# A hybrid mLSTM and forgetting-attention layer: x transposed by TensorE, first loads requested at once, several steps re-timed

### What is the reference?

```python
h = rmsnorm(x, norm_mix_pre)
proj = h @ w_in                                  # (B,S,8208)
q_m, k_m, v_m, i_m, f_m, o_m, q_f, k_f, v_f, f_f, g_a, g_b = split(proj)
log_i = softcap(i_m + b_ml_i); log_f = log_sigmoid(softcap(f_m + b_ml_f))
h_a = mlstm_chunkwise(q_m, k_m, v_m, log_i, log_f)      # 4 heads, matrix state C, n
h_a = rmsnorm(h_a, ml_head_norm) * sigmoid(o_m)
y_a = h_a @ w_branch_a
h_b = forgetting_attention(q_f, k_f, v_f, log_sigmoid(f_f + b_fox_f))   # 8 heads, causal
y_b = h_b @ w_branch_b
merged = sigmoid(g_a + b_gate_a) * y_a + sigmoid(g_b + b_gate_b) * y_b
x = x + rmsnorm(merged @ w_out, norm_mix_post)
h = rmsnorm(x, norm_ffn_pre)
u = causal_dwconv(h @ w_up, conv_w, conv_b)      # width 3
a, g = split(u)
x = x + rmsnorm((gelu(g) * a) @ w_down, norm_ffn_post)
```

### Which lines change?

Blocks of x are transposed by eight TensorE transposes into PSUM and one VectorE copy. The first eight blocks of x get a buffer each, and six weight staging buffers stand ready, so that all these loads are requested up front, in the order x0, x1, w0, w1, x2 to x7, w2 to w5. In the loop an own block's state updates use other PSUM banks, and both updates and the state's scaled copies stand together; `gates_slot2` comes one block later; the key projection of a block that only feeds the state moves ahead of the updates; `gates_fox` and `fox_bias` are spread over the last blocks. In the attention the product with v lags two steps, and the edge row uses the accumulators' banks. The first merge weights are loaded and cast within the last head. In the output projection the scaling and residual lag one block. The next tile's scaling and transposes move from the up-projection's last step to behind the down-projection's blocks.

```diff
+        ce = Carver(0, 34)
+        xin0 = xin + [ce("xe%d" % i, [D], F32) for i in range(4)]
+        wst += [ce("wst%d" % i, [4, 512], F32) for i in (4, 5)]
...
         def A_T(b):
             xsb = xs[b % 2]
             buf, dst = xnT(b * P, P)
-            dma_T(dst, xsb.ap, [xsb], [(buf.u, b)], "trA%d" % (b % 2))
+            tb_ = (TB, RB[0])[b % 2] if b < 8 else TB
+            pb = bank(tb_).bitcast(BF16)
+
+            def f(e):
+                ins = None
+                for kc in range(KC):
+                    ins = e.transpose(pb[:, kc * P:(kc + 1) * P], xsb.ap[:, kc * P:(kc + 1) * P], ident_b.ap)
+                return ins
+            pg.add("pe", f, reads=[xsb, ident_b], writes=[bank_u[tb_]])
+            pg.add("dve", lambda e: e.tensor_copy(out=dst, in_=pb.rearrange("p (a b) -> p a b", a=KC)),
+                   reads=[bank_u[tb_]], writes=[(buf.u, b)])
...
             def upd(c, p):
+                ub, nb0, nc0 = ((SB1, SB0)[p], MB, 324) if own(c) else (RB[p], SB0, 0)
...
-            for b in range(4):
-                A_load(b)
-            pg.add("dve", lambda e: e.tensor_copy(out=Wg.ap, in_=Wgf.ap), reads=[Wgf], writes=[Wg])
+            for it in ("x0", "x1", "w0", "w1", "x2", "x3", "x4", "x5", "x6", "x7", "w2", "w3", "w4", "w5"):
+                (A_load if it[0] == "x" else W_load)(int(it[1:]))
...
+            for b in range(2, 8):
                 if b < 7:
-                    A_sc(b + 1)
+                    A_sq(b + 1)
+                A_sc(b)
+                K_proj(b - 2)
                 A_T(b)
-                if b < 6:
-                    A_sq(b + 2)
-                if b:
-                    A_G(b - 1)
+                A_G(b - 1)
             A_G(7)
             gates_slot(0)
...
                 if own(c):
+                    gs = G_all()
                     num_mm(c)
+                elif own(cn):
+                    upd(c, 0)
+                    upd(c, 1)
+                    gs = G_all()
                 else:
+                    if cn > 5:
+                        K_proj(cn)
+                    else:
+                        V_proj(cn, 0)
                     upd(c, 0)
                     upd(c, 1)
                     if cn == 8:
                         state_step(8)
...
+                    gs = G_all()
...
-                if gs is not None:
-                    gates_slot2(gs)
+                if late is not None:
+                    gates_slot2(late)
+                gs2 = gs
...
-                if ip == 21:
-                    gates_fox()
+                if ip == 22:
+                    fox_ops = captured([gates_fox, fox_bias])
+                if fox_ops:
+                    n_ = -(-len(fox_ops) // max(1, 30 - ip))
+                    for a_, k_ in fox_ops[:n_]:
+                        pg.add(*a_, **k_)
+                    fox_ops = fox_ops[n_:]
...
             def e_qk(h):
-                bk = nextpj()
+                bk = ACC[1][0]
             def e_pv(h):
-                bk = nextpj()
+                bk = ACC[0][0]
...
+            LAG = 2
+            for n in range(nst + LAG):
...
+                    if hl == 7 and nl == 8:
+                        wd_load(0)
+                    if hl == 7 and nl == 40:
+                        wd_cast(0)
                     softm(n)
-                if n >= 1:
-                    tr_ = pv(n - 1)
+                if n >= LAG:
+                    pv(n - LAG)
...
-            wd_load(0)
-            wd_cast(0)
...
-            for n in range(NEXT + 2):
-                en_ = n - 3 if 3 <= n <= 7 else -1
+            for n in range(NEXT + 3):
+                en_ = n - 4 if 4 <= n <= 8 else -1
...
                     rms_rstd(cs, 1.0 / D)
+                eb = n - 1
+                if 0 <= eb < NEXT:
+                    p0, cs = (4, 6, 0, 2)[eb % 4], 66 + eb
+                    pr = bank(p0, 2)
                     tm = tmpd[eb % 2]
...
                 for w in range(NFC + 2):
                     if w < NFC:
                         S0(w, gn + w)
-                    if w == NFC - 1:
-                        E1(ti + 1)
...
+                    E1(ti + 1, ((0, 1), (2,), (3,), ())[ib])
                     cs = 66 + eb
```

More of the change, by code:

```diff
@@ L444, in build_program, with xbuf, wbuf @@
         LOAD_AT = {b: j for j, b in enumerate(range(12, 18), 6)}
+        def xbuf(b):
+            return xin0[b] if b < 8 else xin[b % 4]
         def A_load(b):
             if b < NB:
-                pg.add("sp", lambda e: e.dma_start(out=xin[b % 4].ap, in_=x_d[b * P:(b + 1) * P, :]),
-                       writes=[xin[b % 4]], dma="xin%d" % (b % 4))
+                xg = xbuf(b)
+                pg.add("sp", lambda e: e.dma_start(out=xg.ap, in_=x_d[b * P:(b + 1) * P, :]),
+                       writes=[xg], dma="xin%d" % (b if b < 8 else b % 4))
+        def wbuf(j):
+            return j if j < 6 else j % 4
         def W_load(j):
-            pg.add("sp", lambda e: e.dma_start(out=wst[j % 4].ap.rearrange("p a b -> p (a b)"), in_=wm_d[j, :, :]),
-                   writes=[wst[j % 4]], dma="wst%d" % (j % 4))
+            wb = wst[wbuf(j)]
+            pg.add("sp", lambda e: e.dma_start(out=wb.ap.rearrange("p a b -> p (a b)"), in_=wm_d[j, :, :]),
+                   writes=[wb], dma="wst%d" % wbuf(j))
         def W_cast(j):
             ch, hf = PIECES[j]
+            wb = wst[wbuf(j)]
             dst = Wm.ap[:, 4 * hf:4 * hf + 4, ch * 512:(ch + 1) * 512]
             if CAST_ENG[j] == "act":
-                pg.add("act", lambda e: e.activation(out=dst, in_=wst[j % 4].ap, func=AF.Copy),
-                       reads=[wst[j % 4]], writes=[(Wm.u, (ch, hf))])
-            else:
-                pg.add(CAST_ENG[j], lambda e: e.tensor_copy(out=dst, in_=wst[j % 4].ap),
-                       reads=[wst[j % 4]], writes=[(Wm.u, (ch, hf))])
+                pg.add("act", lambda e: e.activation(out=dst, in_=wb.ap, func=AF.Copy),
+                       reads=[wb], writes=[(Wm.u, (ch, hf))])
+            else:
+                pg.add(CAST_ENG[j], lambda e: e.tensor_copy(out=dst, in_=wb.ap),
+                       reads=[wb], writes=[(Wm.u, (ch, hf))])
         def Wd_(ch):
@@ L470, in A_sq @@
                 return
-            xg = xin[b % 4]
+            xg = xbuf(b)
             pg.add("act", lambda e: e.activation(out=jk.ap, in_=xg.ap, func=AF.Square, accum_out=ssq.ap[:, b:b + 1]),
@@ L478, in A_sc @@
                 return
-            xg, xsb = xin[b % 4], xs[b % 2]
+            xg, xsb = xbuf(b), xs[b % 2]
             pg.add("dve", lambda e: e.scalar_tensor_tensor(
@@ L486, in A_sc @@
                 W_load(LOAD_AT[b])
-            if b < 4 or b > 7:
+            if b > 7:
                 A_load(b + 4)
-            if b == 3:
-                for j in range(4):
-                    W_load(j)
         def A_T(b):
@@ L576, in build_program @@
             Wv = cw("Wv", [KC, P], BF16)
-            kT = [cw("kT%d" % i, [NB * P], BF16) for i in range(2)]
-            vx = [cw("vx%d" % i, [NB, 129], BF16) for i in range(2)]
+            kT1 = cw("kT1", [NB * P], BF16)
+            vx1 = cw("vx1", [NB, 129], BF16)
             qT = [cw("qT%d" % i, [TEXT], BF16) for i in range(2)]
+            kT = [cw("kT0", [NB * P], BF16), kT1]
+            vx = [cw("vx0", [NB, 129], BF16), vx1]
             pT = [cw("pT%d" % i, [512], BF16) for i in range(6)]
@@ L803, in f @@
                         h = 2 * p + i
-                        e.matmul(bank(RB[p])[:, i * 256:(i + 1) * 256], lhsT=k_.ap[:, h, :], rhs=v_.ap[:, h, :],
+                        e.matmul(bank(ub)[:, i * 256:(i + 1) * 256], lhsT=k_.ap[:, h, :], rhs=v_.ap[:, h, :],
                                  start=True, stop=True)
-                        ins = e.matmul(bank(SB0)[:, h:h + 1], lhsT=k_.ap[:, h, :], rhs=wkb.ap[:, c, h:h + 1],
+                        ins = e.matmul(bank(nb0)[:, nc0 + h:nc0 + h + 1], lhsT=k_.ap[:, h, :], rhs=wkb.ap[:, c, h:h + 1],
                                        start=True, stop=True)
@@ L809, in upd @@
                 pg.add("pe", f, reads=[k_, (wkb.u, c // 8)] + [(v_.u, 2 * p + i) for i in range(2)],
-                       writes=[bank_u[RB[p]], bank_u[SB0]])
+                       writes=[bank_u[ub], bank_u[nb0]])
                 for i in range(2):
                     h = 2 * p + i
-                    stt(S_.ap[:, h, :], S_.ap[:, h, :], a_t.ap[:, c, h:h + 1], bank(RB[p])[:, i * 256:(i + 1) * 256],
-                        ALU.mult, ALU.add, [bank_u[RB[p]], (a_t.u, c // 8), (S_.u, h)], [(S_.u, h)])
+                    stt(S_.ap[:, h, :], S_.ap[:, h, :], a_t.ap[:, c, h:h + 1], bank(ub)[:, i * 256:(i + 1) * 256],
+                        ALU.mult, ALU.add, [bank_u[ub], (a_t.u, c // 8), (S_.u, h)], [(S_.u, h)])
                 if p == 1:
                     tt(Ntmp.ap, N_.ap, a_t.ap[:, c, :], ALU.mult, [N_, (a_t.u, c // 8)], [Ntmp])
-                    tt(N_.ap, Ntmp.ap, bank(SB0)[:, 0:4], ALU.add, [Ntmp, bank_u[SB0]],
```

(134 more changed lines are left out.)

10 lines of the change are left out of this document (1 added, 9 removed).

### What does the profiler show before the change?

The page is one execution under the profiler, slowest core; times in us unless marked ns, Lnnn a source line. Parts: engine busy times, 40 slices in busy tenths (PEclk is TensorE's granted clock), DMA queues, the critical chain, the costliest instruction groups (busy, mean ns, idle before and its releaser), DMA issues.

```text
span 1899.3 us, 36289 instructions; the slowest of 8 cores (1884.5 to 1899.3 us)
## 1 busy us (share of the span) xinstructions
PE 1662.6 (88%) x12336; PEld 911.8 (48%) x12336; DVE 826.4 (44%) x1573; ACT 902.5 (48%) x1710; POOL 514.1 (27%) x614
## 2 busy tenths in 40 slices
PE   0467888898999999999998699999779898998998
PEld 0233444444666766766766344444335343443443
DVE  1255346446343343333342132333567377285582
ACT  2334566455166666666668321223455155163361
POOL 1012044244011111111111132332543243343343
PEclk9999999999999999999999799999989899999999
DMA  6675265260621131130210511214545144142331
GB/s 194 165 205 145 67 112 101 56 100 29 112 43 19 32 43 18 32 43 16 35 32 11 138 63 72 90 45 148 157 147 200 55 156 133 67 169 87 122 112 45
DMA packets 135875, 171.62 MB, mean 90 GB/s; under 512 B 106640, under 2 KB 108944, under 8 KB 126480
## 3 DMA queue, kind: packets, MB, share of 16 engines
q1 hardware_dynamic: 112224, 142.89, 25.0%
q0 software_dynamic: 23040, 25.69, 9.4%
q10 hardware_dynamic: 432, 0.72, 0.2%
HBM read 160.63 MB, written 30.15 MB: 100 GB/s over the span
## 4 chain that ended last, share of the span: by engine, by line
PE 73%; DVE 6%; issue 6%; ACT 5%; DMA 4%; POOL 4%; SPq 1%; ACTq 0%; DVEq 0%; POOLq 0%
PE psum L385 45%; PE psum L1026 9%; PE psum L1577 7%; PE psum L1167 6%; PE psum L1498 5%; DMA arena<-arena 3%; DVE arena L507 2%; ACT arena L1147 2%; ACT arena L515 1%; DVE arena L1404 1%; POOL arena L355 1%; DVE arena L504 1%; DVE arena L480 1%; DVE arena L1531 1%; POOL arena L1409 1%
## 5 line engine op out<-in xcount | busy, mean ns | idle before, releaser
L385 PE MATMUL psum<-arena 128*128 128x512 bf16 (+3 forms) x6932 | 1149.9, 312 | 140.3 <-DMA arena<-arena 78.4
L385 PEld LDWEIGHTS psum<-arena 128*128 128x128 bf16 x6932 | 553.7, 99 | 591.9 <-issue 181.6
L1147 ACT ACTIVATE arena<-psum,arena 128x512 bf16<-128x512 f32 (+1 forms) x576 | 370.8, 651 | 199.8 <-PE psum L385 189.4
L1531 DVE SCALAR_TENSOR_TENSOR arena<-psum,arena 128x511 f32<-128x511 f32 x352 | 254.8, 746 | 45.7 <-POOL arena L1520 15.5
L1026 PE MATMUL psum<-arena 128*128 128x512 bf16 (+2 forms) x896 | 226.3, 358 | 10.5 <-DVE arena L1003 8.4
L1003 DVE CAST arena<-psum 128x512 bf16<-128x512 f32 (+2 forms) x176 | 113.4, 648 | 277.1 <-PE psum L1026 154.0
L1167 PE MATMUL psum<-arena 128*128 128x129 bf16 x2112 | 214.9, 221 | 8.2 <-POOL arena L1152 7.4
L1167 PEld LDWEIGHTS psum<-arena 128*128 128x128 bf16 x2112 | 155.9, 98 | 84.1 <-issue 17.5
L1577 PE MATMUL psum<-arena 128*128 128x512 bf16 x704 | 159.2, 389 | 26.1 <-DVE arena L1531 24.3
L1152 POOL TENSOR_TENSOR arena<-arena 128x128 bf16<-128x128 bf16 x128 | 58.0, 457 | 372.9 <-ACT arena L1147 371.3
L1546 POOL TENSOR_TENSOR arena<-arena 128x512 bf16<-128x512 f32 x88 | 114.1, 1296 | 136.9 <-ACT arena L1543 130.4
(11 more groups left out here) (113 smaller groups left out, 1201.3 us busy)
## 6 DMA issues: line engine op xcount, KB each, us to landing
arena<-wup_scr SPq DMA_DIRECT2D x44, 1024.0 KB, 4.9
arena<-x SPq DMA_DIRECT2D x33, 512.0 KB, 4.7
arena<-w_merge SPq DMA_DIRECT2D x32, 512.0 KB, 5.3
arena<-w_mem SPq DMA_DIRECT2D x12, 1024.0 KB, 7.9
wup_scr<-w_up POOLq DMA_DIRECT2D x11, 1024.0 KB, 9.5
arena<-x SPq DMA_DIRECT2D x8, 1024.0 KB, 5.5
out<-arena SPq DMA_DIRECT2D x16, 512.0 KB, 2.6
arena<-w_fox POOLq DMA_DIRECT2D x24, 256.0 KB, 4.5
```

The costliest lines, as they stand in the source:

```text
L385: ins = e.matmul(out_ap, lhsT=l, rhs=r, start=(i == 0), stop=(i == n - 1))
L1147: pg.add("act", lambda e: e.activation(out=pt.ap[:, c0:512], in_=bank(lgb)[:, 0:512 - c0], func=AF.Exp, scale=float(P) ** -0.5, bias=bias_ ...
L1531: pg.add("dve", lambda e, ups=ups, yb=yb, cidx=cidx, sh=sh, jw=jw, ag=ag, w_=w_: e.scalar_tensor_tensor(out=yb.ap[:, ag, sh:w_], in0=ups[: ...
```

### How long did it take before?

| quantity | before |
|---|---|
| time, median of 3 runs | 1902.33 us (1902.31 to 1903.57) |
| profiled execution | 1900.94 us |
| span of the slowest core | 1899.3 us |
| spans of all cores | 1884.5 to 1899.3 us |
| TensorE matmul busy | 1662.6 us (88%) |
| VectorE, ScalarE, GpSimd busy | 826.4, 902.5, 514.1 us |
| DMA | 171.62 MB, mean 90 GB/s |
| share of TensorE in the chain that ended last | 73% |

### Faster or slower?

New time over old: 0.941, so faster.

The changed kernel takes 1790.73 us (median of 4 runs, 1789.04 to 1791.59) against 1902.49 us of the kernel before (median of 4, with the runs that were added to the three of the table). The ratio is 0.941, 95% interval 0.9394 to 0.9427. The profiled execution's slowest core has a span of 1787.5 us.

What follows compares the result with a forecast made beforehand. The prediction took TensorE to set the time in most stages, but DMA transposes queued behind loads in the start. Savings of 67 + 13 + 8 + 10 + 15 + 20 = 133 us gave 1769 us, between 1738 and 1808 us.

Steps and rivals of the forecast that it cites:

- The start: 67 us forecast: Start of the kernel: with TensorE transposes and early loads, the point reached at about 132 us comes near 65 us.
- The mLSTM loop: 13 us less forecast: mLSTM loop: about 32 us of TensorE's waits can go, against 19 us for added transposes; net 13 us off.
- other waits that were to be re-timed: mLSTM loop: TensorE's waits at numerators, gate sums and cumulative sums, 9.5, 10.3 and 9.5 us, re-timed too.
- the 19 us forecast: mLSTM loop: 24 more blocks cost TensorE eight transposes each at 0.1 us, 19 us in all.
- the updates' wait of 17.5 us: mLSTM loop: TensorE waits 17.5 us at state updates, part of the waits of which about 32 us can go.
- The feed-forward: 20 us forecast: Feed-forward: scaling the next tile behind the down-projection blocks takes 20 of the 24.3 us wait.
- The attention: 8 us forecast: Attention: other banks for the edge row and the longer lag of the product with v take 8 us, less certain.
- Merge and output projection: 25 us forecast: Merge: early weight loading and the low clock behind the wait, 10 us; output projection: its waits fall by 15 us.
- The slower side: Whole kernel: start stays load-bound, re-timed waits only change names, TensorE's 26 us are added: 1928 us; slower had chance 0.02.

### Why was the prediction right in total, and wrong in its terms?

**The cause of the outcome.** The kernel became 112 us faster because TensorE stood less in five stretches, and in the last two of them also ran more of its work at the higher clock: 34 us in the start, 14 in the blocks that only feed the state, 20 in the attention, 28 in the merge and output projection and 34 in the feed-forward. Of these 130 us, 18 were given back in the own blocks, where a new PSUM bank made the state updates wait for VectorE. The two largest pieces were shown by runs. TensorE's transposes alone, put into the kernel before with the loads as they were, bring the first update of the mLSTM's state from 94.8 to 63 to 65 us, and the kernel to 1873 to 1876 us. With the next tile's scaling alone put back, the kernel takes 1822.2 us against 1791.3 to 1792.0 of a control (the changed kernel with DMA copies in place of the DMA transposes that it still has; the runs told below without another word are changes of this control).

**The total.** 1769 us were forecast, between 1738 and 1808, and 1790.7 were measured: right in direction and within the range. The sum was 133 us, the kernel gave 112. Four terms were wrong by more than 10 us, in both directions: the start and the mLSTM loop gave 50 us less than forecast, the other stages 29 us more. That the total fell within the range is therefore in part luck.

**The start: 67 us forecast, 34 measured.** The forecast let the point that the kernel before reached at about 132 us come near 65 us, once the first loads were through. That step failed. At 132 us the kernel before stood between the sixth and the seventh block's state update; at 65 us the changed kernel was at the second's. The first update moved from 94.8 to 60.5 us, and the seventh's from 133.7 to 103.8 us (before, then changed):

```profile
133.72 0.27 PE L804 MATMUL psum<-arena 128*128 128x256 bf16 x1
```

```profile
103.84 0.42 PE L825 MATMUL psum<-arena 128*128 128x256 bf16 x1
```

So at that point too the gain is 30 us, not 67: from the first to the seventh update the kernel before took 38.9 us, and the changed one 43.3 us although its first loads were through by then. These were even faster than the forecast had them (52 us at 201 GB/s): DMA moved 311 to 340 GB/s from 10 to 40 us, and they were through before 50 us. The cause that was named, transposes that stood behind loads on the DMA queues, holds. With early loads and a DMA hop in the first eight blocks the first hop took 23.2 us and the first update came at 81.3 us. Asking for the loads early was the smaller half: with the rest of the new start it brings 13.5 us without TensorE's transposes, and 3 to 5 us with them.

The Trainium skill, page "VectorE: DVE Perf Modes", section "Rules for kernel authors", advises TensorE for a 128 x 128 transpose where PSUM will do as the target, and the DMA crossbar otherwise. The traces agree: a block's eight transposes and their copy took 0.6 and 0.7 us, a DMA transpose of a whole block in the first 95 us of the kernel before a median of 4.6 us.

**The mLSTM loop: 13 us less forecast, 4 us more measured.** The blocks for the state alone fell by 14.0 us. TensorE's transposes alone changed that stretch by 1 to 3 us and left 10.8 us of the updates' wait for ScalarE; the rest, about 11 us, goes with the new order, in which this wait fell from 12.2 to 0.8 us (before, then changed):

```profile
PE psum L804 <- ACT arena L515: 12.2, 15, 0.9
```

```profile
PE psum L825 <- ACT arena L533: 0.8, 1, 0.8
```

Of the other waits that were to be re-timed (numerators, gate sums and cumulative sums, 29.3 us), 2.8 us were left after the first update, against a new wait of 9.0 us for ScalarE. The transposes cost less than the 19 us forecast: 0.6 us in each of 24 blocks is 15 us.

The step that failed is in the own blocks. The forecast read the updates' wait of 17.5 us as one that moving the updates would shrink. It grew, from 10.0 to 30.9 us at the own blocks' updates. The update had been given the bank that holds the next block's scores, and may write only when VectorE has read them. VectorE comes to that read behind the scaling of the numerators, for which it waits until GpSimd has raised their mean square to a power (1.07 us in the block at 204.8 us). With the former banks alone put back, and the new order kept, the kernel took 1768.9 us, and the stretch from the first own block to the attention 287.1 us and not 308.5. (That this time equals the 1769 us forecast is chance.) The trap was to look at which engine waits, and not at what else lives in the new bank and when its last reader comes.

**The feed-forward: 20 us forecast, 34 measured, 32 of them by placing the next tile's scaling behind the down-projection blocks** (509.1 us with the old placement alone put back, 477.1 in the control). The mechanism was right. Mis-sized was the price of the wait: the forecast took 20 of 24.3 us, and left the clock out. With the placement undone 27.9 us of waits return, and the granted clock in the three down-projection turns is 0.89 to 0.93, where it is 1.00 in the changed kernel. From the kernel before to the changed one TensorE's busy time in the feed-forward fell from 474.5 to 465.6 us for the same 2464 products.

**The attention: 8 us forecast, 20 measured.** Of this the lag of two steps, by which the product with v now follows the exp, gives 8.3 us: with a lag of one alone the stretch took 534.2 us against 525.9. The forecast had given lag and edge row's banks 8 us together; the other 12 us are the part that it sized too small. About 7 of them are the projections' wait for VectorE, 8.1 us before and 1.0 us with the lag of one. That the edge row's banks took it away is argued and was not run.

**Merge and output projection: 25 us forecast, 27.7 measured.** Waits at the beginning of the merge fell from 14.4 us (10.8 + 2.0 + 1.6) to 4.7, and the one that stays is for the last attention transpose, 4.3 us, as was said. The output projection's waits fell from 19.6 us (9.8 + 6.0 + 3.8) to 4.7. No run took these apart, so which part of the change brought them is not shown.

**The slower side** (a start that stays bound by loads, and re-timed waits that only change their names) did not come about, but its second half did in one place: in the own blocks a re-timed wait did change its name, and came back three times as long.

### What carries over to other kernels?

Before a stage's gain is summed, mark the same operation in the trace by its count or by its first start, and not by a time at which the pattern of the chain seems to change. When a result moves to another bank, list who still reads that bank and on which in-order engine: here the bank was free only when its last reader had come through its own queue. And when a wait of a few us per block goes, count the granted clock behind it as well: in the own blocks 268.4 us of TensorE's work became 259.7 us, for the same instructions, when a wait was made shorter.

### What did the runs show of the hardware?

In these traces a wait of TensorE could cost more than its length. After a wait of 5.42 us at 95.1 us in the changed kernel the granted clock was 0.50, the lower of the two levels (1.2 GHz), from 100.4 to 104.1 us, and eight matmuls of 512 columns took 3.57 us there, against 1.89 us elsewhere. In an own block TensorE worked 3.92 of 4 us, then stood 2.05 us. Behind this wait the granted clock was 1.00 for another microsecond, 0.50 from 211 to 213 us, and 1.00 again from 214 us:

```profile
100.40:104.10 3.70, 3.63 (x10) 1.39 (x11) 1.46 (x3) 1.70 (x4) 1.60 (x2) 0.50 0.92 345
```

```profile
211.00:212.00 1.00, 1.00 (x4) 0.42 (x3) 0.79 (x5) 0.78 (x2) 0.00 (x0) 0.50 0.82 106
...
214.00:215.00 1.00, 1.00 (x14) 0.63 (x13) 0.15 (x1) 0.33 (x3) 1.00 (x2) 1.00 0.38 135
```

Not every wait had this price. With the own blocks' updates back in their former banks, TensorE worked 3.03 of 4 us from 199 us and 3.35 of 4 us from 203 us, with waits of up to 0.97 us, and the granted clock stayed at 1.00.

The Trainium skill, page "TensorE: Matmul & The Clock Gate", section "Part 1: The HAM clock gate", says that the throttled clock is the default and that activity releases it. The 0.50 after the idle stretch agrees with it.

DMA copies of 128 and 256 KB within the core's memory landed after medians of 2.0 and 3.1 us in the control, and the DMA transposes that the changed kernel has in place of these copies after a median of 3.1 us, both sizes together. Behind the early loads a copy of 256 KB took 23.2 us and landed at 41.4 us, about when the loads came to their end; the median of the eight such copies there was 2.9 us. In these runs it mattered more what a transfer was queued behind than what it was.
